# Attention products of the second block with the values stationary, two heads in two column halves, and the probabilities scaled ahead of their turn

## The chip, the cores and the metric

The kernel runs on one core of one Trainium2 chip. Its time is the device time of one execution in microseconds (us); lower is better. Engines are named as the profile names them: PE (TensorE, with PEld for its weight loads), DVE (VectorE), ACT (ScalarE), POOL (GpSimd), SP (SyncE, which issues most DMAs).

## The reference

Two transformer blocks run one after the other on 256 tokens of width 1024, all in float32. The first block (a gated mixer and a differential attention) is untouched here. The second has two attentions of 8 heads, value width 64 each: `o_fox`, with a decay, and `o_mla`. Behind them stand the output projections, a merge, and a mixture of 64 experts.

```python
logits = jnp.einsum('bhqd,bhkd->bhqk', qb, k).astype(jnp.float32) * scale
logits = jnp.where(key_pos[None, :] <= q_pos[:, None], logits, NEG_INF)
p = jax.nn.softmax(logits, axis=-1).astype(v.dtype)
return jnp.einsum('bhqk,bhkd->bhqd', p, v)
...
merged = jax.nn.sigmoid(gate_a) * (o_mla @ w_o_mla) + jax.nn.sigmoid(gate_b) * (o_fox @ w_o_fox)
return merged @ w_out
```

Softmax divides by the sum over the keys of a row; that division may stand before or after the product with the values.

## The kernel before

**Engines and queues.** Every engine runs its own list of instructions in the order written in its section of the program; semaphores tie the lists together. SP issues the weight loads, and each waits until TensorE has used up what lay in its slot. GpSimd meanwhile multiplies a modulation matrix (`w_mod`) with a vector, in pairs of operations on 512 elements.

**Projections.** The large products run in blocks (`fv`, `g0` to `g3`, `of0`, `of1`, `om0`, ...). A block of four steps takes 4 pieces of weights. Per step and half of the tokens TensorE runs 6 matmuls of 512 columns: each float32 number is split into a high and a low part, ScalarE copies the high part of a weight piece (`hl`), VectorE subtracts it for the low part (`rlo`). A piece's high part is written over one that was used six pieces earlier, so ScalarE waits for TensorE to end the step before, and VectorE for ScalarE.

**Attentions.** The 16 heads are worked off as pairs n = 0 to 7 (0 to 3 `o_fox`, 4 to 7 `o_mla`), put in between the steps of projections by the table `PAIRS_IN`: after the second step of a block and after its end. What TensorE does at such a place is the function `pair`, for three pairs at once:

- the **turn** of pair n-1: six 128 x 128 transposes of the exponentials `ex` (probabilities not yet divided), three tiles of lower-triangular blocks per head;
- the **product** of pair n-2 (`weigh`): turned probabilities `att` times values;
- the **scores** of pair n.

Behind the scores VectorE takes the row maxima, ScalarE the exponentials with their row sums. Behind the turn VectorE and ScalarE copy one head's turned tiles each from PSUM to `att` (VectorE the first head). PSUM has four banks for all this, in turn, so the scores of pair n take the bank of the first head's turned tiles and wait until VectorE has copied them. Behind the product VectorE takes reciprocals of the row sums and multiplies the output with them into `mla_o` (tokens on partitions). When four pairs are done, TensorE turns their outputs (`ofT`, `omT`: eight transposes each), ScalarE writes the high part into `L1`, VectorE the low part, and the projections `of0`, `of1` and `om0` (which runs together with `om1`) read them from there.

VectorE has more to do in `g0` and `g1`: the rotary embedding for the second attention (`rope_lat`) is cut into pieces that run between the steps.

**Experts.** Behind `wp0` stand the router, the gathering of tokens and 32 pairs of experts, whose weights flow through 19 slots. A slot is loaded again when TensorE has used what was in it; the 19 first loads are issued during the projections, some of them only after `("omT", 1, 0)`, the last turn of outputs.

Of the kernel before, what the change touches and what calls it, by code (L numbers as in the profile page):

```python
# [76 lines left out]
def two_blocks(nc, D, out):  # L77
    ctx = ExitStack()
    with ctx:
# [58 lines left out]
        mla_o = place("mla_o", [128, 2, 512])  # L138
# [349 lines left out]
        for name in order:  # L488
# [38 lines left out]
            if name == "g2":  # L527
                aux_turn("ofT", "v", (0,))
            if name == "of1":
                aux_turn("omT", "v", (0,))  # L530
# [60 lines left out]
        for name, groups in (("yaT", (0, 4)), ("ybT", (0, 4)), ("mT", (0, 4)), ("hT", (0, 4)), ("ofT", (0,)),  # L591
                             ("omT", (0,)), ("mT2", (0, 4)), ("h3", (0, 4))):
            for j0, m in turn_order(name, groups):
                th.add((name, m, j0))
        for i in range(NP):
            th.add(("d", i, 0)), th.add(("d", i, 1))
        PAIR_TO = {"yaT": (L1, 0), "ybT": (L0, 0), "mT": (L1, 0), "hT": (L0, 0), "omT": (L1, 0), "ofT": (L1, 4),
                   "mT2": (L0, 0)}
# [4 lines left out]


# [119 lines left out]
        def _(e):  # L724
# [21 lines left out]
            def emptied(i):  # L746
# [20 lines left out]
                elif i in (5, 6, 7):  # L767
                    w.wait_ge(pe_aux.sem, pe_aux.at[("omT", 1, 0)])
# [162 lines left out]
        def _(e):  # L931
# [273 lines left out]
            project("om0", L1, l_ready("omT"), {4: lambda: merged_turn2(0)})  # L1205
# [201 lines left out]
        def _(e):  # L1407
# [84 lines left out]
            def weights_of_pair(n0, s):  # L1492
                n = n0 + s
                if 1 <= s < 5:
# [3 lines left out]
                    act(att[:, (n - 1) % 2, 384:768], bank(("t2", n - 1, 1))[:, 0:384], ACT.Copy).then_inc(aux_a.sem, 1)  # L1498

# [188 lines left out]
            rounded("ofT", (0,))  # L1688
# [3 lines left out]
            rounded("omT", (0,))  # L1692
# [142 lines left out]
        def _(e):  # L1835
# [206 lines left out]
            def pair(n0, s, scale):  # L2042
# [6 lines left out]
                if s >= 2:  # L2049
                    p = s - 2  # L2050
                    st0 = stats_at(n - 2)
                    w.wait_ge(*read(("s2", n - 2, 1)))
                    mine(e.reciprocal(st[:, st0 + 8:st0 + 12], st[:, st0:st0 + 4]))
                    rc = st[:, st0 + 8:st0 + 12].rearrange("p (q u) -> p q u", u=2)
                    aux_done(("o2", n - 2))
                    wait_mine()
                    for m in range(2):
                        x = tt(mla_o[:, m, 128 * p:128 * p + 128].rearrange("p (u d) -> p u d", u=2),
                               bank(("o2", n - 2))[:, 0:256].rearrange("p (m u d) -> p m u d", m=2, u=2)[:, m],
                               spread(rc[:, m, :], 64), ALU.mult)  # L2060
                    x.then_inc(aux_v.sem, 1)
                if s < 4:
                    maxes([("s2", n, u) for u in range(2)], stats_at(n), scale)

            def between(name, n):
                for n0, s in PAIRS_IN[name][n] if name in PAIRS_IN else ():
                    pair(n0, s, 1.0 / (96.0 ** 0.5) if n0 else 0.125)

# [726 lines left out]
```

## Time and profile before

| | |
|---|---|
| runs | 1032.46, 1035.47, 1035.4 us; median 1035.4 |
| span of the profiled execution (first to last instruction) | 1030.8 us |
| time of the profiled execution outside that span | not recorded |
| PE busy | 1004.6 us, 97% |
| DVE busy | 554.8 us, 54% |
| ACT busy | 397.5 us, 39% |
| POOL busy | 386.5 us, 37% |
| DMA | 322.33 MB, 313 GB/s in the mean |

Matmuls are pipelined and their ends are modelled, so PE's busy share is an upper bound; the next instruction's start tells more than the length of one. A float32 matmul appears as two records in the trace, one in the fp32r form (the split parts) as one. Idle time of an engine stands in brackets behind a row, with what ended it. Between 400 and 512 us, where the attentions of the second block stand, VectorE is busy about two thirds of the time.

### The profile page before, as it was taken

How to read it: one execution, taken by the hardware profiler on the slowest of the kernel's cores; microseconds unless marked ns; L12 is line 12 of the kernel's file. 1: busy time of each engine (PE TensorE's matmuls, PEld its weight loads, DVE VectorE, ACT ScalarE, POOL GpSimd, SP SyncE). 2: the span in 40 equal slices, each digit the busy share in tenths (PEclk: the TensorE clock that was granted, in tenths of full speed). 3: DMA queues.
4: the chain of work that ended last, by engine and by line, in shares of the span. 5: the costliest groups of instructions: out<-in, count | busy, mean ns of one | idle time of the engine just before them, and what ended most of it. 6: DMA issues, size and time to landing. Idle time of an engine off the chain costs nothing. (4 is left out here: it accounts for less than half of the span.)

```text
span 1030.8 us, 14720 instructions
## 1 busy us (share of the span) xinstructions
PE 1004.6 (97%) x5970; PEld 728.5 (71%) x5970; DVE 554.8 (54%) x1006; ACT 397.5 (39%) x679; POOL 386.5 (37%) x311
## 2 busy tenths in 40 slices
PE   8999999999998899999999999999999999999997
PEld 7878888888887787888787565566656565566653
DVE  5899668867967896766666231222322221222353
ACT  5645777656434754567334121111211121111213
POOL 1399999997983099696000000000000000000000
PEclk9999999999999999999999999999999999999998
DMA  9967676667765396666787899999999999999994
GB/s 320 327 219 238 225 240 206 199 233 256 264 226 189 130 320 213 204 210 209 303 287 308 344 419 415 414 417 416 416 414 417 415 415 416 415 416 416 415 416 185
DMA packets 92789, 322.33 MB, mean 313 GB/s; under 512 B 8848, under 2 KB 11952, under 8 KB 75952
## 3 DMA queue, kind: packets, MB, share of 16 engines
q1 hardware_dynamic: 84592, 291.95, 74.1%
q0 software_dynamic: 7840, 28.90, 8.6%
q8 instruction: 48, 0.79, 0.3%
q10 hardware_dynamic: 288, 0.52, 0.1%
q14 instruction: 21, 0.17, 0.0%
HBM read 319.25 MB, written 2.10 MB: 312 GB/s over the span
## 5 line engine op out<-in xcount | busy, mean ns | idle before, releaser
L935 PE MATMUL ps<-hl,L 128*128 128x512 f32 (+1 forms) x1216 | 330.2, 393 | 7.2 <-DVE L L1841 3.9
L935 PEld LDWEIGHTS ps<-hl,L 128*128 128x128 f32 x1216 | 225.1, 188 | 57.1 <-issue 7.6
L1841 DVE TENSOR_TENSOR rlo<-ring,hl 128x1024 fp32r<-128x1024 f32 (+1 forms) x154 | 221.5, 1458 | 72.0 <-ACT hl L1412 71.4
L935 PE MATMUL ps<-slots_all,xe 128*64 128x256 f32 x2048 | 228.8, 381 | 0.5 <-DVE rt L2649 0.5
L1412 ACT ACTIVATE hl<-ring 128x1024 fp32r<-128x1024 f32 (+1 forms) x154 | 160.3, 1054 | 112.2 <-PE ps L935 102.9
L935 PEld LDWEIGHTS ps<-slots_all,xe 128*64 128x64 f32 x2048 | 144.3, 137 | 75.6 <-issue 5.3
L935 PE MATMUL ps<-rlo,L 128*128 128x512 f32 (+1 forms) x608 | 187.3, 389 | 1.0 <-DVE rlo L1841 0.9
L924 POOL CAST two<-ident 64x128 fp32r<-64x128 f32 x64 | 19.0, 297 | 430.0 <-PE ps L935 428.5
L871 POOL TENSOR_SCALAR mring<-mring,st 128x512 f32<-128x512 f32 x84 | 172.3, 2051 | 2.6 <-DMA mring<-in_w_mod 1.1
L935 PEld LDWEIGHTS ps<-rlo,L 128*128 128x128 f32 x608 | 113.8, 188 | 26.0 <-DVE rlo L1841 2.5
L873 POOL TENSOR_TENSOR macc<-macc,mring 128x512 f32<-128x512 f32 x84 | 125.8, 1498 | 7.0
L935 PE MATMUL ps<-slots_all,hh 128*64 128x512 f32 x496 | 113.3, 594 | 0.4 <-DMA slots_all<-in_w_exp_down 0.4
L1847 DVE SCALAR_TENSOR_TENSOR hh<-ps,gslot,hh 128x256 f32<-128x256 f32 x32 | 15.5, 484 | 181.6 <-ACT hh L1412 181.5
L1412 ACT ACTIVATE hh<-ps 128x256 f32<-128x256 f32 x63 | 24.3, 386 | 197.7 <-PE ps L935 195.9
L1412 ACT ACTIVATE yy<-ps 128x512 fp32r<-128x512 f32 x56 | 31.3, 596 | 152.1 <-PE ps L1312 114.7
L935 PEld LDWEIGHTS ps<-slots_all,hh 128*64 128x64 f32 x496 | 34.9, 137 | 61.1 <-issue 52.8
L1844 DVE TENSOR_SCALAR ppt<-ps,cols 128x128 fp32r<-128x128 f32 x64 | 19.5, 347 | 86.8 <-PE ps L935 86.8
L1841 DVE TENSOR_TENSOR yy<-ps,yy 128x512 fp32r<-128x512 f32 x56 | 36.8, 688 | 48.8 <-ACT yy L1412 48.8
L1312 PE MATMUL ps<-yy,ppt 128*128 128x512 f32 x248 | 63.0, 396 | 0.0
L1312 PEld LDWEIGHTS ps<-yy,ppt 128*128 128x128 f32 x248 | 46.0, 188 | 12.1 <-issue 3.1
L892 POOL DMA_DIRECT2D mring<-in_w_mod x48 | 36.9, 768 | 41.7 <-PE ps L935 26.4
L1412 ACT ACT_TABLE_LOAD x37 | 47.5, 1283 | 6.6 <-PE ps L935 5.2
(240 smaller groups left out, 863.9 us busy)
## 6 DMA issues: line engine op xcount, KB each, us to landing
slots_all<-in_w_exp_gate SPq DMA_DIRECT2D x64, 1024.0 KB, 22.3
slots_all<-in_w_exp_up SPq DMA_DIRECT2D x64, 1024.0 KB, 21.9
slots_all<-in_w_exp_down SPq DMA_DIRECT2D x62, 1024.0 KB, 22.8
ring<-in_w_in SPq DMA_DIRECT2D x48, 1024.0 KB, 5.9
mring<-in_w_mod POOLq DMA_DIRECT2D x48, 512.0 KB, 4.7
ring<-in_w_out SPq DMA_DIRECT2D x8, 1024.0 KB, 6.2
ring<-in_w_ple_gate SPq DMA_DIRECT2D x4, 1024.0 KB, 5.3
ring<-in_w_branch_a SPq DMA_DIRECT2D x4, 1024.0 KB, 5.8
```

The costliest lines, as they stand in the source:

```text
L871: e.tensor_scalar(v, v, s, None, ALU.mult).then_inc(mac, 1)
L873: e.tensor_tensor(acc, acc, v, ALU.add).then_inc(mac, 1)
L892: e.dma_start(mring[:, n % 2, :].rearrange("p (a b) -> p a b", a=2), kn(D["w_mod"], 512 * c, 512 * c + 512)[:, 2 * q:2 * q + 2]).then_inc( ...
L924: x = e.tensor_copy(two[s, i % 2, :].rearrange("p (e c) -> p e c", e=2), spread(ident[s, 64 * r + 2 * i:64 * r + 2 * i + 2], 64))
L935: return e.matmul(o, l, r, start=start, stop=stop)
L1312: return e.matmul(PS[n][:, :], l, r, start=start, stop=stop, skip_group_check=not opened)
L1412: return e.activation(o, i, f, **kw)
L1841: return e.tensor_tensor(o, a, b, op)
L1844: return e.tensor_scalar(o, a, s1, s2, op0, op1) if op1 is not None else e.tensor_scalar(o, a, s1, None, op0)
L1847: return e.scalar_tensor_tensor(out=o, in0=a, scalar=s, in1=b, op0=op0, op1=op1)
```

## The change

The values become the stationary operand and the turned probabilities the moving one, so an output comes out with its features on partitions and the tokens along the row. The two heads of a pair have 64 features each: their outputs go to partitions 0 to 63 and 64 to 127 of one bank. That is the form in which the projections read `L1`, so `ofT`, `omT`, their transposes, copies and subtractions and the tile `mla_o` (whose place in memory stays empty) go. ScalarE copies an output's high part into `L1` (`heads_pair`), VectorE subtracts for the low part. Since tokens no longer lie on partitions there, the division by the row sums moves to before the turn: VectorE scales `ex` in place (`normalised`), counts `normed`, and TensorE's turn waits for that. The tiles of a head are turned in the order 0, 2, 1, so that the two tiles of the first 128 keys lie side by side.

```diff
@@ (VectorE, SP) names and waits
+        def heads_pair(n, q):
+            return L1[:, q, n + 4 if n < 4 else n - 4, :]
...
-                    w.wait_ge(pe_aux.sem, pe_aux.at[("omT", 1, 0)])
+                    w.wait_ge(pe_aux.sem, pe_aux.at[("o2", 7)])
@@ TensorE, pair()
-                    wait_read(("s2", n - 1, 1))
+                    w.wait_ge(normed, n)
...
-                        for j in range(3):
-                            x = tr(b[:, 128 * j:128 * j + 128], ex[:, (n - 1) % 3, u, 128 * j:128 * j + 128])
+                        for o, j in enumerate((0, 2, 1)):
+                            x = tr(b[:, 128 * o:128 * o + 128], ex[:, (n - 1) % 3, u, 128 * j:128 * j + 128])
...
-                    weigh(b, n - 2, [lambda kt, u=u: v[:, kt, 64 * (2 * (s - 2) + u):64 * (2 * (s - 2) + u) + 64]
-                                     for u in range(2)], 64)
+                    for kt in range(2):
+                        for u in range(2):
+                            a = 384 * u + 256 * kt
+                            x = mm(b[64 * u:64 * u + 64, 128 * kt:256], v[:, kt, 64 * (2 * s - 4 + u):64 * (2 * s - 3 + u)],
+                                   att[:, n % 2, a:a + 256 - 128 * kt], kt == 0, kt == 1)
+                    taken(x)
@@ TensorE, projections
-            turn("ofT", lambda m, j: mla_o[:, m, 128 * j:128 * j + 128], lambda m, j0: wait_read(("o2", 3)), (0,))
...
-                project(name, L1[:, :, 4:8, :], l_ready("ofT"))
-            turn("omT", lambda m, j: mla_o[:, m, 128 * j:128 * j + 128], lambda m, j0: wait_read(("o2", 7)), (0,))
+                project(name, L1[:, :, 4:8, :], lambda m, kk: wait_read(("o2", kk)))
...
-            project("om0", L1, l_ready("omT"), {4: lambda: merged_turn2(0)})
+            project("om0", L1, lambda m, kk: wait_read(("o2", 4 + kk)), {4: lambda: merged_turn2(0)})
@@ ScalarE, behind its copy of the turned tiles
+                if s >= 2:
+                    aux_done(("o2", n - 2))
+                    act(heads_pair(n - 2, 0), bank(("o2", n - 2))[:, 0:256], ACT.Copy).then_inc(th.sem, 1)
...
-            rounded("ofT", (0,))
...
-            rounded("omT", (0,))
@@ VectorE, pair(), behind its copy of the turned tiles
-                    mine(e.reciprocal(st[:, st0 + 8:st0 + 12], st[:, st0:st0 + 4]))
...
-                        x = tt(mla_o[:, m, 128 * p:128 * p + 128].rearrange("p (u d) -> p u d", u=2),
...
+                    w.wait_ge(th.sem, th.at[("o2", n - 2)])
+                    tt(heads_pair(n - 2, 1), bank(("o2", n - 2))[:, 0:256], heads_pair(n - 2, 0).bitcast(F32), ALU.subtract)\
+                        .then_inc(aux_v.sem, 1)
...
+            def normalised(n):
+                st0 = stats_at(n)
+                rc = st[:, st0 + 8:st0 + 12].rearrange("p (q u) -> p q u", u=2)
+                w.wait_ge(*read(("s2", n, 1)))
+                mine(e.reciprocal(st[:, st0 + 8:st0 + 12], st[:, st0:st0 + 4]))
+                wait_mine()
+                for qt in range(2):
+                    E = ex[:, n % 3, :, 128 * qt:256 * qt + 128]
+                    x = tt(E, E, spread(rc[:, qt, :], 128 + 128 * qt), ALU.mult)
+                x.then_inc(normed, 1)
...
@@ VectorE, project(): pairs scored so far are scaled after the casts of step 0 and of step 3
+                    if n == 0 or n == 3:
+                        normalise()
...
-            completed("ofT", (0,))
...
-            completed("omT", (0,))
```

Three places in the lists of the engines show what moves. The first is TensorE at the end of `of1`: the product of pair 7 (`att`), then the transposes of outputs (`mla_o`), the sum for a gate (`macc`) and the first projections of `om0`. Before:

```order
L935 MATMUL ps<-bs,att 128x64 x6
L939 MATMUL ps<-ident,mla_o 128x128 x8
L935 MATMUL ps<-macc,ones 128x512
L935 MATMUL ps<-hl,L_70 128x512 x4
L935 MATMUL ps<-rlo,L_70 128x512 x2
```

After:

```order
L939 MATMUL ps<-att,bs 64x256 x2
L939 MATMUL ps<-att,bs 64x128 x2
L939 MATMUL ps<-macc,ones 128x512
L939 MATMUL ps<-hl,L_70 128x512 x4
L939 MATMUL ps<-rlo,L_70 128x512 x2
```

The product has four instructions instead of six, named with the operands the other way round, and the transposes are gone; the sum for the gate follows the product.

The second is VectorE in `g2` and at its end, from the casts of steps 2 and 3 (`rlo`) over the copy of pair 4's turned tiles (`att`) and the row maxima of pair 5 (TENSOR_REDUCE) to the casts of `g3`. Before:

```order
L1841 TENSOR_TENSOR rlo<-ring,hl 128x1024 x2
L2048 COPY att<-ps 128x384
L2007 TENSOR_REDUCE st<-ps 128x1 x2
L1844 TENSOR_SCALAR st<-st 128x1 x2
L2007 TENSOR_REDUCE st<-ps 128x1 x2
L1844 TENSOR_SCALAR st<-st 128x1 x2
L1841 TENSOR_TENSOR L_70<-ps,L_70 128x4x128 x2
L1841 TENSOR_TENSOR rlo<-ring,hl 128x1024 x2
L2048 COPY att<-ps 128x384
L2053 RECIPROCAL st<-st 128x4
```

After:

```order
L1849 TENSOR_TENSOR rlo<-ring,hl 128x1024 x2
L2068 RECIPROCAL st<-st 128x4
L1849 TENSOR_TENSOR ex<-ex,st 128x2x128
L1849 TENSOR_TENSOR ex<-ex,st 128x2x256
L2056 COPY att<-ps 128x384
L2015 TENSOR_REDUCE st<-ps 128x1 x2
L1852 TENSOR_SCALAR st<-st 128x1 x2
L2015 TENSOR_REDUCE st<-ps 128x1 x2
L1852 TENSOR_SCALAR st<-st 128x1 x2
L1849 TENSOR_TENSOR rlo<-ring,hl 128x1024
L2068 RECIPROCAL st<-st 128x4
L1849 TENSOR_TENSOR ex<-ex,st 128x2x128
```

The scaling of pair 4 (RECIPROCAL and two rows on `ex`) stands between the casts and the copy, the one of pair 5 between the first and the second cast of `g3`, and the subtractions for the turned outputs of the first attention (two of 4x128) are gone.

The third is VectorE in `g0`, from the rope pieces (`rt`, `bs`) behind pair 1's maxima to the work of the next place, where the copy of pair 1's turned tiles stands. Before:

```order
L1841 TENSOR_TENSOR rt<-bs,cs 128x128 x4
L1841 TENSOR_TENSOR bs<-rt 128x8x16 x2
L1841 TENSOR_TENSOR rlo<-ring,hl 128x1024
L1841 TENSOR_TENSOR rt<-bs,cs 128x128 x4
L1841 TENSOR_TENSOR bs<-rt 128x8x16 x2
L1841 TENSOR_TENSOR rlo<-ring,hl 128x1024
L1841 TENSOR_TENSOR rt<-bs,cs 128x16 x4
L1841 TENSOR_TENSOR bs<-rt 128x16 x2
L2048 COPY att<-ps 128x384
L2053 RECIPROCAL st<-st 128x4
L1841 TENSOR_TENSOR mla_o<-ps,st 128x128 x2
```

After:

```order
L1849 TENSOR_TENSOR rt<-bs,cs 128x128 x4
L1849 TENSOR_TENSOR bs<-rt 128x8x16 x2
L1849 TENSOR_TENSOR rlo<-ring,hl 128x1024
L1849 TENSOR_TENSOR rt<-bs,cs 128x128 x4
L1849 TENSOR_TENSOR bs<-rt 128x8x16 x2
L1849 TENSOR_TENSOR rlo<-ring,hl 128x1024
L2068 RECIPROCAL st<-st 128x4
L1849 TENSOR_TENSOR ex<-ex,st 128x2x128
L1849 TENSOR_TENSOR ex<-ex,st 128x2x256
L1849 TENSOR_TENSOR rt<-bs,cs 128x16 x4
L1849 TENSOR_TENSOR bs<-rt 128x16 x2
L2056 COPY att<-ps 128x384
```

The scaling of pair 1 comes between the last cast and the last pieces of rope, and the scaling of pair 0's output (`mla_o`) has become a subtraction into `L1`.

## Rows read from the trace of the kernel before

**Rows 1.** Windows: busy (x instructions) per engine, granted clock, DMA share, GB/s.

```profile
565.00:570.00 5.00, 5.00 (x43) 3.02 (x43) 1.44 (x4) 0.31 (x1) 0.59 (x2) 1.00 0.11 16
...
600.00:700.00 100.00, 100.00 (x708) 60.65 (x708) 25.91 (x59) 17.95 (x37) 4.08 (x14) 1.00 1.02 415
```

**Rows 2.** Chain that ended last: start, us, what held it.

```profile
973.22 22.59 DMA slots_all<-in_w_exp_down
```

**Rows 3.** Timeline of TensorE (PE), pair 3's product to turn 4: start, us, instructions.

```profile
454.36 1.45 PE L935 MATMUL ps<-bs,att 128*128 128x64 f32 x12
...
455.62 0.49 PE L935 MATMUL ps<-mnegr,identr 128*128 128x256 f32 x2
...
457.20 1.18 PE L935 MATMUL ps<-hl,L 128*128 128x512 f32 x4
...
462.78 0.82 PE L939 MATMUL ps<-ident,ex 128*128 128x128 f32 x6
```

**Rows 4.** Timeline of TensorE in the expert stage.

```profile
643.11 0.38 PE L939 MATMUL ps<-ident,hh 128*128 128x128 f32 x2
...
643.42 7.13 PE L935 MATMUL ps<-slots_all,xe 128*64 128x256 f32 x64
```

**Rows 5.** Timeline of TensorE at the two sets of output transposes.

```profile
465.01 1.04 PE L939 MATMUL ps<-ident,mla_o 128*128 128x128 f32 x8
...
465.80 1.17 PE L935 MATMUL ps<-hl,L 128*128 128x512 f32 x4
...
498.57 1.45 PE L935 MATMUL ps<-bs,att 128*128 128x64 f32 x12
...
501.53 1.02 PE L935 MATMUL ps<-macc,ones 128*128 128x512 f32 x2
...
502.76 1.17 PE L935 MATMUL ps<-hl,L 128*128 128x512 f32 x4 [0.21 <-DVE L L1841]
```

**Rows 6.** Timeline, VectorE and ScalarE behind pair 4's scores; the page's rlo group.

```profile
458.82 1.22 DVE L1841 TENSOR_TENSOR rlo<-ring,hl 128x1024 fp32r<-128x1024 f32 x1
...
459.67 0.21 ACT L1412 ACTIVATION_READ_ACCUMULATOR ex<-ps,st 128x1 f32 x1
...
460.31 1.06 ACT L1412 ACTIVATE hl<-ring 128x1024 fp32r<-128x1024 f32 x1 [0.43 <-PE ps L935]
...
461.41 1.23 DVE L1841 TENSOR_TENSOR rlo<-ring,hl 128x1024 fp32r<-128x1024 f32 x1 [1.37 <-ACT hl L1412]
...
L1841 DVE TENSOR_TENSOR rlo<-ring,hl 128x1024 fp32r<-128x1024 f32 (+1 forms) x154 | 221.5, 1458 | 72.0 <-ACT hl L1412 71.4
```

**Rows 7.** Timeline, VectorE and TensorE between pair 1's scores and pair 2's.

```profile
417.66 1.15 DVE L1841 TENSOR_TENSOR rt<-bs,cs 128x128 f32<-128x128 f32 x4
...
418.84 1.63 DVE L1841 TENSOR_TENSOR bs<-rt 128x128 f32<-128x128 f32 x2
...
421.58 0.82 PE L939 MATMUL ps<-ident,ex 128*128 128x128 f32 x6
...
422.24 1.45 PE L935 MATMUL ps<-bs,att 128*128 128x64 f32 x12
...
422.57 0.49 DVE L1841 TENSOR_TENSOR bs<-rt 128x128 f32<-128x128 f32 x2
...
424.24 0.42 DVE L1841 TENSOR_TENSOR rt<-bs,cs 128x16 f32<-128x16 f32 x4
...
424.88 0.55 DVE L2048 COPY att<-ps 128x384 f32<-128x384 f32 x1
```

**Rows 8.** Waits of TensorE: total us, times, longest.

```profile
PE ps L935 <- DVE att L2048: 2.4, 2, 1.8
```

**Rows 9.** Timeline of VectorE, three rows that give prices.

```profile
425.35 0.17 DVE L2053 RECIPROCAL st<-st 128x4 f32<-128x4 f32 x1
...
438.82 1.54 DVE L1841 TENSOR_TENSOR rt<-bs,cs 128x16 f32<-128x16 f32 x4
...
506.53 0.69 DVE L1841 TENSOR_TENSOR bs<-bs 128x512 f32<-128x512 f32 x1
```

More of the change, by code:

```diff
@@ L137, in two_blocks @@
         macc = place("macc", [128, 2, 512])
-        mla_o = place("mla_o", [128, 2, 512])
+        pos[0] += 4096
         ex = place("ex", [128, 3, 2, 384])
@@ L526, in two_blocks @@
                 aux_turn("km", "va")
[L527 to L530, printed above, removed]
         aux_dense = len(aux_names)
@@ L590, in two_blocks @@
         th = Events(sem("th"))
-        for name, groups in (("yaT", (0, 4)), ("ybT", (0, 4)), ("mT", (0, 4)), ("hT", (0, 4)), ("ofT", (0,)),
-                             ("omT", (0,)), ("mT2", (0, 4)), ("h3", (0, 4))):
+        for name, groups in (("yaT", (0, 4)), ("ybT", (0, 4)), ("mT", (0, 4)), ("hT", (0, 4)), ("o2", ()),
+                             ("mT2", (0, 4)), ("h3", (0, 4))):
             for j0, m in turn_order(name, groups):
                 th.add((name, m, j0))
+            if name == "o2":
+                for n in range(8):
+                    th.add(("o2", n))
         for i in range(NP):
             th.add(("d", i, 0)), th.add(("d", i, 1))
-        PAIR_TO = {"yaT": (L1, 0), "ybT": (L0, 0), "mT": (L1, 0), "hT": (L0, 0), "omT": (L1, 0), "ofT": (L1, 4),
-                   "mT2": (L0, 0)}
+        PAIR_TO = {"yaT": (L1, 0), "ybT": (L0, 0), "mT": (L1, 0), "hT": (L0, 0), "mT2": (L0, 0)}
+        def heads_pair(n, q):
+            return L1[:, q, n + 4 if n < 4 else n - 4, :]
         def pair_of(name, m, j0, q):
@@ L602, in pair_of @@
             return L[:, q, k0 + j0:k0 + j0 + 4, tok(m)]
+        normed = sem("normed")
         def stats_at(n):
@@ L2049, in pair, with normalise @@
                 if s >= 2:
-                    p = s - 2
-                    st0 = stats_at(n - 2)
-                    w.wait_ge(*read(("s2", n - 2, 1)))
-                    mine(e.reciprocal(st[:, st0 + 8:st0 + 12], st[:, st0:st0 + 4]))
[L2054 to L2057, printed above, removed]
-                        x = tt(mla_o[:, m, 128 * p:128 * p + 128].rearrange("p (u d) -> p u d", u=2),
-                               bank(("o2", n - 2))[:, 0:256].rearrange("p (m u d) -> p m u d", m=2, u=2)[:, m],
-                               spread(rc[:, m, :], 64), ALU.mult)
-                    x.then_inc(aux_v.sem, 1)
+                    w.wait_ge(th.sem, th.at[("o2", n - 2)])
+                    tt(heads_pair(n - 2, 1), bank(("o2", n - 2))[:, 0:256], heads_pair(n - 2, 0).bitcast(F32), ALU.subtract)\
+                        .then_inc(aux_v.sem, 1)
                 if s < 4:
                     maxes([("s2", n, u) for u in range(2)], stats_at(n), scale)
+            def normalised(n):
[8 more added lines that the diff above has]
+                x.then_inc(normed, 1)
+            scored = []
+            def normalise():
+                while scored:
+                    normalised(scored.pop(0))
             def between(name, n):
@@ L2067, in between @@
                     pair(n0, s, 1.0 / (96.0 ** 0.5) if n0 else 0.125)
+                    if s < 4:
+                        scored.append(n0 + s)
             def project(name, evac=None, at={}, aside=0, passes=False):
```

## The prediction

> **What bounds the kernel now.** I read the windows first, then the chain that ended last, then the timelines of TensorE, VectorE and ScalarE between 416 and 512 us, where the second block's attentions stand. Late in the run the expert stage moves 416 GB/s with the DMA engines full, window after window [rows 1], and the chain that ended last is TensorE's except for one wait for expert weights at 973 us [rows 2]. The reader is to see that this does not make the end a matter of DMA alone: from 565 to 570 us the DMA engines are nearly idle at 0.11 [rows 1]. All slots are then full, and the stream starts again only when TensorE has used up the first pair of experts. So a microsecond that TensorE gains or loses ahead of the expert stage moves the start of both TensorE's and the DMA's long run, and I count it once, in full, at the end.
>
> In the attentions TensorE does nothing but projections (a step of 12 matmuls takes 2.7 us: two steps and a little lie between 457.20 and 462.78 [rows 3]) and, after every second step, the work of the pairs. So the change is worth what it takes off TensorE there, less what TensorE then waits for.
>
> **What comes off TensorE.** The product of one pair is 6 matmuls of 64 columns, which the trace shows as 12 records: 454.36 to 455.62, 1.26 us [rows 3]. After, it is 4 matmuls, 8 records: four of 256 columns, four of 128, alternating between two column halves. The trace of before has this form in the expert stage: 64 records of 256 columns on 64-column weights in 7.13 us, 111 ns each [rows 4]. Four of them are 0.45 us, four of half the width 0.22, together 0.67. On entering that form two small transposes take 0.31 us (643.11 to 643.42 [rows 4]), where six take 0.66 (421.58 to 422.24 [rows 7]), 0.11 each: about 0.1 us is lost at one change of form, and a product has two. Bounds: 0.67 with free changes; 1.07, if the four short records keep the 105 ns that a record of 64 columns has now [rows 3] and the changes cost 0.2. I take 0.67 + 0.2 = 0.87, so 0.39 us less per pair and 3.1 us for the eight (1.5 to 4.7).
>
> The Trainium skill, "TensorEngine Tiling (Array Packing)", Key Properties, says that a change of tiling mode drains TensorE. This speaks against the change, which adds 16 of them; the trace agrees, with the 0.1 us above. With free changes the term would be 4.7 us.
>
> The outputs come out already turned, so two sets of eight transposes go. The first is 465.01 to 465.80, 0.8 us. The second is more than its transposes: the product before it ends at 498.57 + 1.26 = 499.83, the next work (a sum of `macc` for a gate) begins at 501.53, so 1.7 us of output, wait and transposes go, and another 0.2 us that om0 waited for its turned input [rows 5]. Sum: 3.1 + 0.8 + 1.9 = 5.8 us. The new evacuation (ScalarE copies 256 elements, VectorE subtracts) has the sum for the gate and the first matmuls of om0 ahead of its reader, 1.0 + 1.36 us, and costs nothing there. Elsewhere VectorE's subtraction waits for ScalarE's copy, and behind it are queued the row maxima; but these wait for scores that take 1.58 us after the product (455.62 to 457.20 [rows 3]), more than copy and subtraction together, so nobody waits longer.
>
> **What comes in its way.** The scaling moves from after the product to before the turn, and TensorE's turn of pair n now waits for it, where it waited only for ScalarE's exponentials. On VectorE it is a reciprocal and two multiplications of 256 and 512 elements. The reciprocal takes 0.17 us and 0.1 to its successor; 512 elements of this form take 0.69 [rows 9], so I take 0.27 + 0.34 + 0.69 = 1.3 us. Behind it on VectorE stand the casts of the weights' low parts (rlo), and then the copy of the turned probabilities, without which TensorE cannot reuse a PSUM bank for the next scores. The order decides when it starts:
>
> Pairs scored inside a block (1, 3, 4 and 6) are scaled after the casts of steps 2 and 3. The cast of step 3 cannot be early: its high part waits for TensorE to end step 2 (460.31), so rlo runs at 461.41, 4.2 us after the scores ended at 457.20, and ends at about 462.64 [rows 6]. Scaling then ends at 463.94, while TensorE stands ready for the turn at 462.78 [rows 3]: a stall of 1.2 us at turns 4 and 6, if nothing else is late.
>
> Pairs scored at a block's end (0, 2, 5, 7) are scaled after one cast, whose high part now waits behind the exponentials. These end 2.7 us after the scores (459.88 against 457.20 [rows 3, 6]); 1.06 for the high part, 1.2 for rlo and 1.3 make 6.3 us against the 5.5 in which TensorE returns: 0.8 us at turns 0 and 5. At 2 and 7 such a sum of 1.0 us lies between (501.53 to 502.76 less the wait of 0.21 [rows 5]) and the stall is about 0.
>
> Turn 1 is the dear one. VectorE works without a gap from 417.66 to 424.88 (rope and casts, 7.2 us), and today TensorE waits 1.8 us for the copy at its end [rows 8]. With 0.8 us of lag from turn 0 VectorE starts at 418.5. Of the 7.2 us the last 0.64 (two small rope rows from 424.24) now stand behind the scaling, and of the 1.1 us by which the pair of rope rows at 418.84 exceeds the other (1.63 against 0.49 [rows 7]) I take most to be gone, since it then starts later: 5.8. So scaling ends at 418.5 + 5.8 + 1.3 = 425.6; TensorE would be ready at 422.4: a stall of 3.2 us, in place of 1.8.
>
> Turn 3 is as turn 4, plus a rest of rope ahead of the casts, 0.4 to 1.5 us (1.54 at 438.82 [rows 9], 0.42 for such rows undisturbed, at 424.24 [rows 7]): 1.9 us.
>
> Contention: an rlo is 1.22 us undisturbed [rows 6] and 1.46 in the mean of 154 [rows 6], and the excess comes in lumps (1.63 against 0.49 above) while GpSimd is at work. Both multiplications of the scaling read SBUF twice, where the multiplication they replace read PSUM. I add 0.4 us at turns 4 and 5; bounds are 0 and 1.1 for each.
>
> **The sum**, as lag behind the kernel before: after turn 0 +0.8; turn 1 adds 3.2 - 1.8 and gives 0.4 back only in part (the scores wait for the copy): +1.6; turn 2, with 0.4 off and a later copy, +1.6; turn 3 +1.9 - 0.4 = +3.1; pair 3's product +2.7; turn 4 +1.6 and the first transposes off, +3.5; turn 5 +1.2 for scaling, +0.45 for the copy that comes a cast later, -0.6 for the wait of this kind that it has today (two such waits are 2.4, less the 1.8 of turn 1 [rows 8]), -0.4: +4.1; turn 6 +1.2 - 0.4 = +4.9; products 6 and 7, +4.1; the second transposes, -1.9: +2.2. So 5.8 us are saved and about 8 lost, and the end comes 2.2 us later. On the profiled execution's span of 1030.8 us that is 1033.0. The runs shown have a median of 1035.4, 4.6 us above that span (what lies around it); I put the change on the median: 1037.6, or +0.2%. A measurement of this kernel can tell 0.3%, 3.1 us, from no change.
>
> **Rivals.** (a) Slower: the port between VectorE and GpSimd. If the second multiplication meets a GpSimd operation at each of turns 0, 3, 4, 5 and 6, at 1.1 us each (the 1.63 against 0.49 of [rows 7]) in place of the 0.8 counted, the lag is 2.2 + 5.5 - 0.8 = 6.9 us: 1042.3. It makes the kernel measurably slower as soon as two of the five are met. For it: the mean of rlo is 0.24 above its best. Against it: most rlo's near the turns are undisturbed. By the Trainium skill, "SBUF — State Buffer", Who interferes with whom, a VectorE instruction with two SBUF inputs and a GpSimd one that reads SBUF exclude each other for a whole instruction; the lumps agree with it, and by it alone this rival would be the likeliest.
>
> (b) Level or a little faster: neither contention nor a price for changing form. Then the products save 4.7, turn 5's and 4's extra 0.8 goes, turns 1, 2 and 3 lose about 2 less: 2.2 - 1.6 - 0.8 - 2 = -2.2 us, 1033.2.
>
> (c) Clearly faster: the scaling is hidden, because the casts ahead of it are done when the exponentials end. Then 5.8 us and the two waits for copies of today (2.4 [rows 8]) are gained but for some 2 us at turn 1: -6.2, 1029.2. Against it stand 460.31 and 461.41 of [rows 6].
>
> (d) Nothing behind 510 us moves, since DMA holds the end: 1035.4. Against it the idle DMA of 565 to 570 us [rows 1].
>
> **Chances.** The forecast with its own range, +0.5 to +4 us: 0.42; (a) 0.25; (b) 0.17; (c) 0.11; (d) 0.05. Faster by over 0.3%: (c) and a little of (b), 0.14. Slower by over 0.3%: (a) and the upper end of the forecast, 0.34. Between: 0.52. The range that leaves out the middle of (c) and what lies beyond (a): 1030.5 to 1042.5; the forecast's own is 1035.9 to 1039.4.
>
> **What would show it.** Right: TensorE's turns (matmuls of ex) stall behind VectorE's ex in the waits, about 3 us at turn 1 and 1 to 2 at turns 3 to 6; products of 8 records in 0.8 to 0.9 us; no transposes of the outputs; the first gate of the experts at some 2 us after 565. Wrong: turns that follow the projections without a gap; products of 1 us and more; a granted clock below 1.00 after the stall of turn 1; an expert stage that starts earlier or later without the end moving by as much.

## The result and the profile after

The changed kernel takes 1042.0 us in the median (1041.1 to 1042.3) against 1035.4 before: a ratio of 1.0072, with a 95% interval of 1.0054 to 1.0091. The forecast was 1037.6, that is +2.2 us; measured are +6.6. A fourth execution took 1423.0 us at a granted clock of 0.668; the ratio leaves it out, and without it the median is 1041.7.

Two facts about times are needed to read this. The time of an execution lies only 1.7 us above its span (after: 1042.3 and 1040.6), so the profile of before, span 1030.8, belongs to the run of 1032.46 us. And before has two levels of its own: of 69 executions timed beside the experiments, 27 had a mean granted clock of 0.996 to 0.999 and a median of 1032.4 us, 42 had 0.993 to 0.995 and a median of 1035.5. The profile shows one of the first kind, the median is one of the second.

The head of the page of the kernel after: span, then busy time, share and instructions of each engine.

```profile
span 1040.6 us, 14632 instructions
PE 1007.6 (97%) x5922; PEld 725.7 (70%) x5922; DVE 564.6 (54%) x1010; ACT 399.0 (38%) x683; POOL 390.3 (38%) x311
```

TensorE's waits for rows on `ex`, after (total us, times, longest); before had the two waits for copies of [rows 8] instead:

```profile
PE ps L943 <- DVE ex L1849: 10.4, 5, 3.5
```

They lie at turns 0, 1, 3, 4 and 6: 1.00, 3.50, 2.42, 1.76 and 1.76 us. Timeline of TensorE after, turn 1 to the scores of pair 3 (start, us, instructions, idle time before and what ended it):

```profile
426.09 0.87 PE L943 MATMUL ps<-ident,ex 128*128 128x128 f32 x6 [3.50 <-DVE ex L1849]
426.89 1.51 PE L939 MATMUL ps<-att,bs 128*64 128x256 f32 x8
428.33 0.80 PE L939 MATMUL ps<-mnegr,identr 128*128 128x256 f32 x2
428.92 2.76 PE L939 MATMUL ps<-bs 66*128 66x128 f32 x12
431.48 1.92 PE L939 MATMUL ps<-macc,ones 128*128 128x512 f32 x2
432.40 2.16 PE L939 MATMUL ps<-hl,L 128*128 128x512 f32 x4
434.40 0.62 PE L939 MATMUL ps<-rlo,L 128*128 128x512 f32 x2
...
438.94 0.82 PE L943 MATMUL ps<-ident,ex 128*128 128x128 f32 x6
439.69 0.87 PE L939 MATMUL ps<-att,bs 128*64 128x256 f32 x8
440.49 0.50 PE L939 MATMUL ps<-mnegr,identr 128*128 128x256 f32 x2
440.83 1.50 PE L939 MATMUL ps<-bs 66*128 66x128 f32 x12
```

A product of the new form takes 0.80 us (439.69 to 440.49). The same eight records take 1.44 us (426.89 to 428.33) right behind the stall of turn 1, and the scores after them 3.15 instead of 1.58: from soon after 426.9 to about 434.4 TensorE runs at the lower of its two levels, 1.2 GHz. The windows show it: busy time of PE, PEld, DVE, ACT and POOL with their instructions, then the granted clock, DMA share and GB/s:

```profile
424.00:434.00 10.00, 7.91 (x33) 5.88 (x34) 5.74 (x21) 3.96 (x12) 0.42 (x1) 0.66 0.72 209
434.00:447.00 13.00, 13.00 (x73) 10.72 (x72) 9.71 (x25) 7.26 (x15) 12.41 (x8) 1.00 0.38 122
447.00:458.00 11.00, 8.57 (x53) 6.58 (x52) 6.88 (x11) 5.15 (x10) 10.06 (x9) 0.84 0.55 187
472.00:482.00 10.00, 8.74 (x42) 7.70 (x43) 5.62 (x15) 5.84 (x13) 9.49 (x7) 0.83 0.52 159
```

0.66, 0.84 and 0.83 stand behind the stalls of turns 1, 3 and 4. In the profile of before the clock is 1.00 from 405 to 510 us.

At the end of the attentions (compare [rows 5]) the transposes are gone, and the sum for the gate follows pair 7's product without a gap:

```profile
510.08 0.87 PE L939 MATMUL ps<-att,bs 128*64 128x256 f32 x8
510.88 1.12 PE L939 MATMUL ps<-macc,ones 128*128 128x512 f32 x2
511.45 1.49 PE L939 MATMUL ps<-hl,L 128*128 128x512 f32 x4
```

That sum began at 501.53 before. From it to the end of the span it is 529.3 us before and 529.7 after (529 to 530.5 in every kernel below), so all that is lost ahead of it is found at the end. I call the time from pair 0's scores to this sum the **attention stretch**. It is the measure for all that follows: 94.7 us before (406.85 to 501.53), 104.4 after (406.49 to 510.88).

The third thing the profile shows is VectorE beside GpSimd, here behind pair 4's scores. Timeline of VectorE after:

```profile
469.96 1.23 DVE L1849 TENSOR_TENSOR rlo<-ring,hl 128x1024 fp32r<-128x1024 f32 x1 [0.96 <-ACT hl L1419]
471.11 0.17 DVE L2068 RECIPROCAL st<-st 128x4 f32<-128x4 f32 x1
471.31 1.89 DVE L1849 TENSOR_TENSOR ex<-ex,st 128x256 f32<-128x256 f32 x2
473.84 0.56 DVE L2056 COPY att<-ps 128x384 f32<-128x384 f32 x1 [0.64 <-PE ps L943]
```

Timeline of GpSimd (POOL) after, in the same stretch:

```profile
469.03 1.58 POOL L875 TENSOR_SCALAR mring<-mring,st 128x512 f32<-128x512 f32 x1
470.69 1.63 POOL L877 TENSOR_TENSOR macc<-macc,mring 128x512 f32<-128x512 f32 x1
472.30 2.25 POOL L875 TENSOR_SCALAR mring<-mring,st 128x512 f32<-128x512 f32 x1
```

The cast's row starts 4.2 us after the scores (469.96 against 465.79), as forecast. But the two multiplications take 1.89 us, where they take 1.03 at turns 1 and 7, when GpSimd is idle. They end 0.9 us after GpSimd's row has ended at about 472.3, as if the first of them had stood nearly until then. GpSimd's next row in turn takes 2.25 us; the row of the same kind at 469.03 takes 1.58.

### The profile page after: what moved, and what is told of

It reads as the page before. It is cut to its first block and busy times, and to the rows that moved or that the text cites. A ratio compares the mean times of both kernels' runs of the same rounds, so it can differ in the third digit from the quotient of the medians.

```text
span 1040.6 us, 14632 instructions
## 1 busy us (share of the span) xinstructions
PE 1007.6 (97%) x5922; PEld 725.7 (70%) x5922; DVE 564.6 (54%) x1010; ACT 399.0 (38%) x683; POOL 390.3 (38%) x311
## 5 line engine op out<-in xcount | busy, mean ns | idle before, releaser
L875 POOL TENSOR_SCALAR mring<-mring,st 128x512 f32<-128x512 f32 x84 | 176.0, 2095 | 3.3 <-DMA mring<-in_w_mod 1.8
```

Source lines behind the costliest of these rows:

```text
L875: e.tensor_scalar(v, v, s, None, ALU.mult).then_inc(mac, 1)
```

## The experiments

Each kernel was timed beside the kernel before on the same chip. Before's median there lay between 1034.3 and 1035.6 us, so the ratios given with the results compare better than the medians.

| kernel | median us | clock of the profile | attention stretch us |
|---|---|---|---|
| before | 1035.4 | 0.997 | 94.7 |
| after | 1042.0 | 0.992 | 104.4 |
| e1_fill | 1038.8 | 0.998 | 101.1 |
| e2_no_scale | 1026.9 | 0.999 | 88.8 |
| e3_early | 1032.1 | 0.996 | 93.0 |
| e4_pool_small | 1034.8 | 0.997 | 93.7 |
| b_again (before once more) | 1034.6 | 0.999 | 94.7 |
| b_pool_small | 1030.4 | 0.998 | 92.5 |
| e5_early_rope4 | 1031.3 | 0.998 | 93.4 |
| e6_early_fill | 1030.3 | 0.997 | 92.1 |
| b_rope4 | 1033.7 | 0.995 | 96.9 |
| e7_act_scale | 1042.1 | 0.988 | 105.9 |
| e8_early_pool | 1026.6 | 0.998 | 88.6 |

Theories on the table: the stalls made the clock fall, and that is the missing time (clock); or VectorE's scaling is stretched by GpSimd far beyond the 0.8 us counted (contention, the prediction's rival (a)).

**e1_fill: is it the clock?** TensorE's waits are filled with products that nothing reads.

```diff
+FILL = (3, 14, 0, 9, 6, 0, 6, 0)
...
+                    b = take(("t2", n - 1, 0))
+                    for _ in range(FILL[n - 1]):
+                        mm(b[:, 0:128], ones[:, :], ones[:, :], True, True)
                     w.wait_ge(normed, n)
```

> The changed kernel, with TensorE kept at work while it waits for the scaling: ahead of the wait of turns 0, 1, 3, 4 and 6 it runs 3, 14, 9, 6 and 6 small products of a constant into the bank that the turn then overwrites, about as long as the stalls of the profile after (1.0, 3.5, 2.4, 1.8, 1.8 us). The stalls stay as they are. Theory (clock): behind the stalls at turns 1, 3 and 4 the granted clock falls, and the scores, products and transposes there take 3.3, 1.5 and 1.6 us longer than their kind elsewhere; with TensorE at work the clock stays at 2.4 GHz and about 6 us come back: 1035 to 1037 us, no row of scores above 1.6 us. Rival (contention: the slow rows behind the stalls come from VectorE and GpSimd, not from the clock): 1042 us as the changed kernel.

Measured: 1038.8 us (1.0043, 1.0028 to 1.0057). The windows of e1_fill at the three places of the fall:

```profile
424.00:434.00 10.00, 9.63 (x64) 7.88 (x63) 6.80 (x22) 5.38 (x13) 3.12 (x3) 1.00 0.73 210
447.00:458.00 11.00, 9.73 (x68) 8.03 (x67) 7.55 (x10) 4.43 (x8) 10.41 (x8) 1.00 0.69 219
472.00:482.00 10.00, 8.57 (x51) 6.79 (x50) 6.84 (x15) 5.75 (x14) 9.49 (x7) 1.00 0.51 171
```

And what is left of TensorE's waits for `ex` (total us, times, longest):

```profile
PE ps L944 <- DVE ex L1853: 4.7, 7, 1.4
```

The clock stays at 1.00, so the falls do follow from TensorE's standing still. But only 3.3 us of the 9.7 in the stretch come back, less than expected: at full clock TensorE comes earlier and meets waits that its slowness had covered (0.52 us at turn 2 and 1.43 at turn 5, none at either in the kernel after). Timeline of TensorE in e1_fill at turns 2, 3 and 5; at turn 3 the wait stands behind 2.2 us of filling:

```profile
436.58 0.85 PE L944 MATMUL ps<-ident,ex 128*128 128x128 f32 x6 [0.52 <-DVE ex L1853]
...
448.77 0.87 PE L944 MATMUL ps<-ident,ex 128*128 128x128 f32 x6 [1.26 <-DVE ex L1853]
...
479.55 0.85 PE L944 MATMUL ps<-ident,ex 128*128 128x128 f32 x6 [1.43 <-DVE ex L1853]
```

The stretch is still 6.4 us longer than before's, at the same clock.

**e2_no_scale: what does the rest of the change save?** The scaling is left out and the turn waits for the exponentials again; outputs are not divided by their row sums.

```diff
-                    w.wait_ge(normed, n)
+                    wait_read(("s2", n - 1, 1))
-                    if n == 0 or n == 3:
-                        normalise()
```

> The changed kernel with the scaling of the probabilities left out (so the attention outputs are not divided by their row sums); the turn waits for ScalarE's exponentials, as in the kernel before. Theory (stalls and clock): everything that the change costs comes through the wait for the scaling, so the 5.8 us forecast for products and transposes appear in full, with some 2 us for the wait of the scores at turn 1: 1027 to 1030 us, and a clock of 1.00 from 400 to 510 us. Rival (the products are dearer than forecast, or the new evacuation through ScalarE and VectorE delays the scores): 1033 us or more.

Measured: 1026.9 us (0.9933, 0.9909 to 0.9958), a stretch 5.9 us shorter than before's; the sum of savings in the prediction was 5.8. So what is lost is lost by the scaling and the wait for it: 15.6 us of stretch lie between this kernel and the kernel after.

**e4_pool_small and b_pool_small: contention.** From about 400 us on, GpSimd's operations on `w_mod` are cut to 8 columns, in the kernel after and, as a control, in the kernel before; the modulation values are then computed from a part of the matrix.

```diff
+                if q >= 32:
+                    v, acc = v[:, 0:8], acc[:, 0:8]
```

> The changed kernel with GpSimd's modulation work from 400 us on cut to 8 columns of 512 (quarters 32 and later, so the modulation values of those parts are wrong), which leaves the port between GpSimd and VectorE nearly free there. Theory (order and clock): the two rows of the scaling fall from 1.31 and 1.89 us to 1.03 each, the stalls at turns 3, 4 and 6 become 0.5 to 0.9 us shorter, and the clock falls less often: 1036 to 1040 us; turn 1's stall of 3.5 us, where GpSimd is idle anyway, stays with the clock behind it. Rival (a) of the prediction (contention is what makes the change slow): 1034 to 1036 us, with turn 1 too getting shorter.

> The kernel before with GpSimd's operations on w_mod cut to 8 columns from the 33rd quarter on (the modulation values are computed from a part of the matrix only): the control for the same cut in the kernel after, which gave 1034.8 us against 1042.0. Theory (contention acts on the scaling that the change put ahead of the turn): before gains little of its own, 0 to 2 us at the attentions; and as its wait of 1.8 us shrinks it may keep its clock in all executions, so 1030 to 1033 us. Rival (GpSimd slows the casts and rope of both kernels alike): before gains as much as after did, some 6 us, and comes to about 1027 to 1029 us.

Measured: 1034.8 us (1.0000, 0.9987 to 1.0012) and 1030.4 us (0.9952, 0.9935 to 0.9968). VectorE from 405 to 510 us, by shape (count | busy us, mean ns): first the kernel after, then e4_pool_small.

```profile
L1849 DVE TENSOR_TENSOR ex<-ex,st 128x256 f32<-128x256 f32 x8 | 6.3, 783 | 0.3
L1849 DVE TENSOR_TENSOR ex<-ex,st 128x512 f32<-128x512 f32 x8 | 5.4, 679 | 0.0
L2442 DVE COPY bs<-bs 128x256 f32<-128x256 f32 x2 | 1.8, 904 | 0.0
```

```profile
L1851 DVE TENSOR_TENSOR ex<-ex,st 128x512 f32<-128x512 f32 x8 | 5.5, 684 | 0.0
L1851 DVE TENSOR_TENSOR ex<-ex,st 128x256 f32<-128x256 f32 x8 | 3.4, 429 | 0.3
L2444 DVE COPY bs<-bs 128x256 f32<-128x256 f32 x2 | 0.6, 284 | 0.0
```

In the kernel after only the first multiplication of a pair is stretched, 783 ns against 429, and so are the two copies of 256 elements within `bs`, which stand ahead of turn 3, 904 against 284. TensorE's waits for `ex` in e4_pool_small sum to 5.9 us, against 10.4 in the kernel after:

```profile
PE ps L945 <- DVE ex L1851: 5.9, 6, 2.4
```

The stretch between the kernels without GpSimd's load and at a clock of 1.00 is 93.7 us after and 92.5 before: +1.2 us for the change. With the load, at the same clock, it is 101.1 (e1_fill) and 94.7. So GpSimd costs the kernel after 7.4 us and the kernel before 2.2: the change adds 5.2 us of contention to the path. Before is hit as well, the casts most (first before, then b_pool_small):

```profile
L1841 DVE TENSOR_TENSOR rlo<-ring,hl 128x1024 fp32r<-128x1024 f32 x23 | 31.8, 1391 | 13.9 <-ACT hl L1412 13.5
```

```profile
L1843 DVE TENSOR_TENSOR rlo<-ring,hl 128x1024 fp32r<-128x1024 f32 x23 | 28.0, 1223 | 14.8 <-ACT hl L1414 14.4
```

That is 3.9 us of stretched casts, but VectorE has idle time behind them (13.9 us of waits for `hl`), and little of it reaches TensorE. The expected 1036 to 1040 us of the clock theory for e4_pool_small did not come; what its rival expected did, 1034 to 1036 us and a shorter wait at turn 1 (2.36 us instead of 3.50).

The medians of the two kernels lie further apart than their profiles, 4.4 us (1034.8 and 1030.4). Seven of the ten runs of e4_pool_small have a clock of 0.993 or 0.994 and lie near 1035, the three at 0.997 near 1032; all four of b_pool_small have 0.998. So without GpSimd's load the change still costs the clock in most executions, some 3 us.

**e3_early: the same scaling, ahead of the casts.**

```diff
                 for n, (t, _) in enumerate(steps_of[name]):
+                    if n == 0 or n == 3:
+                        normalise()
                     for g in ready_with[t]:
...
-                    if n == 0 or n == 3:
-                        normalise()
```

> The changed kernel with the same scaling, placed ahead of the cast of step 0 or 3 on VectorE instead of behind it. Theory (order on VectorE): the exponentials end 2.7 us after the scores, the scaling then 4.0 to 4.6 after them, and TensorE returns after 5.5: no stall at turns 0, 4, 5 and 6, 1 us or less at turn 3, and at turn 1 a wait of some 2.5 us for the copy instead of 3.5 for the scaling. Without stalls of over 1.7 us the clock stays up except perhaps behind turn 1: 1029 to 1033 us. Rival (VectorE is too full in all of this stage, wherever the scaling stands): the casts come late in its place, hl or rlo waits appear on TensorE, and the time stays above 1037 us.

Measured: 1032.1 us (0.9975, 0.9963 to 0.9987), faster than both. Timeline of VectorE in e3_early, behind pair 4's scores:

```profile
460.17 1.36 DVE L1849 TENSOR_TENSOR rlo<-ring,hl 128x1024 fp32r<-128x1024 f32 x1
461.45 0.18 DVE L2068 RECIPROCAL st<-st 128x4 f32<-128x4 f32 x1
461.66 1.91 DVE L1849 TENSOR_TENSOR ex<-ex,st 128x256 f32<-128x256 f32 x2
463.50 1.21 DVE L1849 TENSOR_TENSOR rlo<-ring,hl 128x1024 fp32r<-128x1024 f32 x1
```

Timeline of TensorE in e3_early, turn 4:

```profile
464.09 0.81 PE L943 MATMUL ps<-ident,ex 128*128 128x128 f32 x6
```

The two multiplications are stretched here as well (1.91 us), but they end at about 463.5, before TensorE arrives at 464.09. At this turn the place costs, not the operation. Left are 2.35 us at turn 1, behind the rope, still for the scaling and not, as expected, for the copy, and 1.29 us for a copy behind turn 5. At turn 1 the clock falls again, as the window of e3_early shows:

```profile
424.00:434.00 10.00, 10.00 (x50) 7.65 (x49) 7.25 (x23) 5.89 (x13) 4.25 (x3) 0.83 0.66 195
```

**e8_early_pool: is contention dear by its place?** The order of e3_early, with GpSimd cut as in e4_pool_small.

> The kernel after with the scaling ahead of the casts (as in e3_early) and GpSimd's operations on w_mod cut to 8 columns from the 33rd quarter on (the modulation values are computed from a part of the matrix only). It asks whether contention is dear in itself or by its place. From pair 0's scores to the gate's sum ahead of om0 the cut gave 2.2 us in the kernel before and 7.4 us in the kernel after (101.1 without a fall of the clock, 93.7 with the cut). Theory (place): with the scaling early, stretched rows end before TensorE comes, so the cut gives as little as in before, 1 to 3 us beside the fall of the clock that it may remove: a stretch of 89 to 91.5 us against 92.1 in e6_early_fill, and 1027 to 1030 us. Rival (the scaling's stretched rows cost the same wherever they stand): the cut gives 5 us and more again, a stretch of 87 us or less, below 1026 us.

Measured: 1026.6 us (0.9919, 0.9899 to 0.9940), a stretch of 88.6 us, a little below the theory's 89 to 91.5 and above the rival's 87. Against e6_early_fill, also without a fall of the clock at turn 1, contention costs 3.5 us in the early order, against 7.4 in the late one and 2.2 in before. The place decides more than half of it, not all.

**e6_early_fill and e5_early_rope4: the rest at turn 1.** To e3_early comes either the filling, at turn 1 alone, or a shorter chain of rope on VectorE.

```diff
+FILL = (0, 9, 0, 0, 0, 0, 0, 0)
...
-                project(name, aside=6)
+                project(name, aside=4)
```

The first line is e6_early_fill's, the others are e5_early_rope4's.

> The kernel after with the scaling ahead of the casts (as in e3_early), and nine matmuls of a constant tile that nothing reads put into TensorE's wait of 2.35 us at turn 1. Clock theory: in e3_early the granted clock behind that wait is 0.83 in 424:434 us, which is about 1.7 us of time at the lower level; with the filling it stays at 1.00 and the time falls by 1 to 2 us, to 1030 to 1031 us. Rival (the lower clock costs nothing here, as VectorE is late anyway): the same time as e3_early, 1032 us.

> The kernel after with the scaling ahead of the casts (as in e3_early) and the rope pieces spread wider: four per step instead of six in g0 and g1, so that VectorE's chain ahead of the scaling of pair 1 is about 1.5 us shorter. Theory (what is left of the loss at turn 1 is VectorE's chain of rope ahead of the scaling, and a stall short enough keeps the clock): the wait of TensorE at turn 1 falls from 2.35 us to 0.5 to 1 us, the granted clock stays at 1.00, 1028 to 1031 us. Rival (the pieces only move: the rest of rope now stands ahead of the copies and casts of a later place): the time stays at 1031 to 1033 us, with a new wait at turn 2 or 3.

Measured: 1030.3 us (0.9955, 0.9939 to 0.9972) and 1031.3 us (0.9970, 0.9955 to 0.9985). In e6_early_fill the window behind turn 1 reads:

```profile
424.00:434.00 10.00, 9.20 (x53) 7.33 (x54) 8.06 (x24) 5.89 (x13) 4.58 (x3) 1.00 0.70 203
```

The clock theory holds at this place: no work is taken away, products that nothing needs are added, and the kernel is 1.8 us faster than e3_early in the median, though the intervals overlap; in the profiles the stretch is 0.9 us shorter (92.1 against 93.0). This is the fastest version found that computes the right result, 4 to 5 us below the median of before and 2.1 below its runs at the higher clock. In e5_early_rope4 the wait at turn 1 falls from 2.35 to 1.17 us and the clock keeps 1.00, but waits for copies come up (1.07 us at 425 and 1.71 at 447): both the theory's and the rival's part, and no measurable gain over e3_early.

**b_again and b_rope4: does before lose its clock too?** Before unchanged, for a second profile, and before with the rope pieces spread (`aside=4`).

> The kernel before once more, unchanged, for a second profile. Its timed runs lie in two groups: 1031.2 to 1032.8 us with a mean granted clock of 0.998 or 0.999, and 1033.5 to 1036.0 us with 0.993 to 0.995. If before loses the clock in most of its executions just as the kernel after does, a profile from the upper group shows a stretch with a granted clock below 1.00 between 410 and 510 us, most likely behind TensorE's wait of 1.8 us for the copy near 423 us, worth about 3 us. Then the median of before holds about 3 us of slow clock, and the fair comparison with the forecast is against 1032.4 us. Rival: the two groups come from elsewhere (the expert stage, a transfer), and the clock is 1.00 throughout the attentions in both.

> The kernel before with the rope pieces spread wider (four per step instead of six in g0 and g1), which shortens VectorE's chain ahead of the copy that TensorE waits 1.85 us for at 425 us. Theory (before loses its granted clock behind that wait in about two executions of three, at some 3 us): with a shorter wait all executions lie at a mean clock of 0.997 or more and at 1030 to 1032.5 us; the upper group of times is gone. Rival (the two groups of times have nothing to do with this wait): both groups are still there, median 1034 to 1035 us. It is also the fair partner for the best version of the kernel after (1030.3 us).

b_again gave 1034.6 us (1.0005, 0.9990 to 1.0019), but its profile fell on a run at 0.999 and shows no fall, so it decides nothing. b_rope4 gave 1033.7 us (0.9996, 0.9982 to 1.0009): both levels are still there, so the expectation that a shorter wait removes the lower one missed. The lower one came in 3 of its 10 runs, against 42 of 69 of before. Its profile caught a run at 0.995, and the fall is in it, near the place where the kernel after has its first. Timeline of TensorE in b_rope4:

```profile
424.67 0.50 PE L935 MATMUL ps<-mnegr,identr 128*128 128x256 f32 x2 [1.02 <-DVE att L2048]
425.01 2.01 PE L935 MATMUL ps<-bs 66*128 66x128 f32 x12
426.82 1.91 PE L935 MATMUL ps<-macc,ones 128*128 128x512 f32 x2
427.74 2.21 PE L935 MATMUL ps<-hl,L 128*128 128x512 f32 x4
```

The window of b_rope4 there:

```profile
424.00:434.00 10.00, 9.33 (x39) 7.34 (x40) 5.67 (x16) 3.95 (x11) 5.00 (x3) 0.83 0.78 247
```

Here the sum of `macc` takes 0.92 us (426.82 to 427.74) instead of the 0.46 of full clock. A kernel with before's products and before's order thus loses its clock behind a wait of 1.02 us. That before itself does so in its runs at 0.993 to 0.995 is likely, but no profile of such a run exists.

**e7_act_scale: another engine.** ScalarE multiplies, behind the exponentials, and VectorE keeps only the reciprocal, ahead of the casts as in e3_early.

```diff
+                    w.wait_ge(rcp, n + 1)
+                    for u in range(2):
+                        for qt in range(2):
+                            E = ex[:, n % 3, u, 128 * qt:256 * qt + 128]
+                            x = act(E, E, ACT.Copy, scale=st[:, st0 + 8 + 2 * qt + u:st0 + 9 + 2 * qt + u])
```

> The kernel after with the two multiplications of the scaling taken from VectorE and given to ScalarE, as four copies with a scale per row, right behind the exponentials and ahead of ScalarE's next casts; VectorE keeps the reciprocal, ahead of its casts as in e3_early. Theory (what the scaling loses is VectorE's stretching beside GpSimd): ScalarE's four copies take 0.3 to 0.4 us each at every turn, none stretched, and VectorE's rows on ex are gone, so turns wait for it little except at turn 1, where the reciprocal still stands behind the rope; 1029 to 1032 us. Rival (ScalarE is as tight there: its 1.4 us come ahead of the high parts, and these ahead of VectorE's casts): the waits only change their name, the projections wait for casts, 1032 to 1037 us.

Measured: 1042.1 us (1.0067, 1.0045 to 1.0089), beyond the rival's range. Timeline of ScalarE in e7_act_scale, turn 1:

```profile
424.70 1.49 ACT L1420 ACTIVATE ex<-ex,st 128x128 f32<-128x128 f32 x4 [3.93 <-DVE st L2076]
426.10 1.05 ACT L1420 ACTIVATE hl<-ring 128x1024 fp32r<-128x1024 f32 x1
```

Timeline of TensorE in e7_act_scale, the turn behind it:

```profile
426.25 0.88 PE L944 MATMUL ps<-ident,ex 128*128 128x128 f32 x6 [3.92 <-ACT ex L1420]
```

The four copies take 1.49 us at each of the eight turns, whether GpSimd works beside them or not. By the Trainium skill, "SBUF — State Buffer", Who interferes with whom, ScalarE never waits for another engine at SBUF; the trace agrees. But ScalarE stands 3.93 us for the reciprocal, which is queued on VectorE behind the rope, and the next cast `hl` is queued behind ScalarE's wait. TensorE's other long wait, 3.60 us at 485.68, is for VectorE's copy of turned tiles, which stands behind two casts that had waited 2.51 us for `hl`. The waits changed their name, as the rival said, and grew.

## Why the prediction was wrong, by its steps

**What held.** The savings: 5.9 us measured in e2_no_scale against 5.8. The product: 0.80 us and 0.09 more on entering (438.94 to 439.69 is 0.75 for six transposes, against 0.66 in [rows 7]), together 0.89 against 0.87, with the price of a change of form in it. The order on VectorE: scaling of pair 1 ends at 426.0 us, forecast 425.6. Behind the stretch both kernels take the same 529 us, so what is lost in it reaches the end: rival (d) is out. The stalls of the kernel after, 1.00, 3.50, 2.42, 1.76, 0 and 1.76 us at turns 0, 1, 3, 4, 5 and 6, stand against 0.8, 3.2, 1.9, 1.6, 1.2 and 1.2. That their sums agree, 10.4 against 9.9, is luck, as the next two steps show.

**The step that failed: contention, priced at 0.8 us.** At the same clock the change costs 6.4 us of stretch (e1_fill against before) where 2.2 were forecast. Without GpSimd's load it costs 1.2 us; the forecast's 2.2 less its 0.8 is 1.4. The added contention measures 5.2 us instead of 0.8, and that difference, 4.4 us, is all of the miss at the same clock. The turns show the same: from the end of its projections to the first transpose TensorE stands 14.3 us over all turns of e1_fill and 6.8 over those of e4_pool_small, against 9.9 forecast; the most is at turn 3, 3.4 against 1.1 us.

That 1.2 came so near 1.4 is luck in part: without the load TensorE's waits for `ex` are 5.9 us where the forecast had 9.1 beside contention, but the waits for copies that the change saves are then 0.4 us in before and not the 2.4 of [rows 8].

The working took "most rlo's near the turns are undisturbed" for a sign about the scaling. The multiplications were stretched at six of eight turns (1.31 or 1.89 us against 1.03), and a copy ahead of turn 3 as well. Rival (a), with 1042.3 us and 0.25, had the cause and nearly the size, 5.5 us for 5.2, but not the rows: it took 1.1 us for the second multiplication at five turns, where the kernel after has 0.28 or 0.86 us on the first at six turns, and other rows ahead of the turns are stretched too. By the Trainium skill, "SBUF — State Buffer", Who interferes with whom, a VectorE instruction with two inputs from SBUF and a GpSimd one that reads SBUF shut each other out, and by that alone, the prediction said, this rival would be the likeliest; the runs agree, with the 783 against 429 ns above. The trace of before could have told more: its casts already lose 3.9 us to GpSimd in this stretch, where VectorE's idle time takes it up. The scaling was put at the one point of VectorE's list where nothing takes it up.

**The step that was not priced: a stall cost its own length and no more.** Behind three of the stalls the clock fell to the lower level. That is worth 3.3 us (104.4 less 101.1). It also makes the agreement of the stalls look better than it is, since a slowed TensorE comes later and waits less: at full clock, in e1_fill, turns 3 and 4 come 3.4 and 1.9 us after TensorE is there (filling and wait together), against 1.9 and 1.6 forecast, and turn 5 waits 1.43. "A granted clock below 1.00 after the stall of turn 1" was named as a sign that the prediction is wrong, but no term and no rival carried it.

**The baseline.** The 4.6 us between span and median are 1.7 of surroundings and about 3 of the lower clock that before has in most of its runs. Since both medians hold a loss of about 3 us by the clock, it nearly cancels between them: the difference of the medians is 6.6 us, that of the two profiles 9.8 (1040.6 less 1030.8). In the stretch, 9.7 us are 1.2 for the change without load, 5.2 contention, 3.3 clock. The sum is what the profiles show. The split is made from kernels that each changed one thing, and the filling also moved rows against GpSimd's: in e1_fill the multiplications take 1.2 us more in all than in the kernel after (933 against 783 ns for the first), the copies within `bs` 0.8 us less. So each share is uncertain by about 1 us.

**Open:** why TensorE keeps its clock behind some stalls and not behind others of the same length, and where before loses it. One kernel can go either way: the profile of e4_pool_small shows 1.00 behind a stall of 2.36 us, yet seven of its ten runs have a mean clock of 0.993 or 0.994.

## What to carry to other kernels

When an operation on VectorE moves to a place where TensorE waits for it, look whether GpSimd works there and price it at its stretched length, however undisturbed the neighbouring rows are; the same rows a cast earlier in VectorE's order cost nothing at turn 4 (1.91 us, done half a microsecond before TensorE came). Do not add a stall on TensorE at its own length alone: read the granted clock in the windows behind the stalls that are there already and the mean clocks of several runs (the profile of before showed 1.00 behind its stall of 1.80 us), and try an experiment that fills the stall. And compare a profile with a median only after looking which clock each of them had.

## What the runs showed of the hardware

Unexpected was how short a stall can be and still cost the clock. It fell behind stalls of 3.50, 2.42 and 1.76 us in the kernel after, 2.35 us in e3_early and 1.02 us in b_rope4; it stayed at 1.00 behind 1.76 us at turn 6 of the kernel after, 1.80 us in the profile of before, 2.25 us in e2_no_scale and 2.36 us in the profile of e4_pool_small. At the lower level the product's eight records take 1.44 us instead of 0.80. With nine unused products in the wait of e3_early at turn 1 the clock held (e6_early_fill, 1.00).

Also unexpected was how GpSimd's load falls on two multiplications in a row. In the kernel after only the first is stretched (783 against 429 ns; the second 679 against 684), and at turn 4 GpSimd's next row then takes the longer time (2.25 against 1.58 us). That is no rule: in e6_early_fill one row of the second kind takes 1.79 us.
